# A hybrid decoder block on eight cores: the last two rows of the down product taken by halves of F, and the last stage's loads and operands placed between the halves

## The edit

In the second token half the weight blocks of the last two rows go in the order row 14 second half of F, row 15 second half, row 14 first half, row 15 first half, with both rows' banks open in between. Everything in the last stage that can lie over the second half of `aT` is laid there: the loaded operand of token half 1 (`uG[1][0:4]`), and the second and third gate weight buffers (`wp`). Three of the four loads of that operand and the second gate weight load are issued once the second halves are done. `gate_sums(0)` moves from row 14 to row 11, `gate_sums(1)` to row 14; `gate_operands` is split into single operations, each with its own count of `s_guc`, which are spread over the end of the down product and units 0 and 1. The embedding `pTb` is loaded in two halves, after the down product. `wd` and `ext` change places in both token halves.

```diff
-        wd = [at(o, [128, 22, 128], BF16) for o in (144, 172, 150)]
+        wd = [[at(o, [128, 22, 128], BF16) for o in oo] for oo in ((172, 144, 150), (172, 150, 144))]
...
-        uG = [[at(o + 8 * i, [128, 8, 512], BF16) for i in range(7)] for o in (0, 100)]
+        uG = [[at(o, [128, 8, 512], BF16) for o in oo] for oo in ((0, 8, 16, 24, 32, 40, 48), (100, 108, 116, 124, 56, 64, 72))]
...
-        wp = [at(o, [128, 18, 256], BF16) for o in (156, 56, 89)]
-        eG = [[at(o, [128, 8, 128], BF16) for o in oo] for oo in ((169, 178, 98), (172, 174, 176))]
-        pTb = at(65, [128, 2, S], BF16)
+        wp = [at(o, [128, 18, 256], BF16) for o in (156, 132, 141)]
+        eG = [[at(o, [128, 8, 128], BF16) for o in oo] for oo in ((169, 178, 154), (172, 174, 176))]
+        pTb = at(80, [128, 2, S], BF16)
...
-        h3 = [at(73 + 4 * i, [128, HT], F32) for i in range(4)]
+        h3 = [at(o, [128, HT], F32) for o in (150, 88, 92, 96)]
...
+        DOWN = [[(n, half) for n in range(16) for half in range(2)],
+                [(n, half) for n in range(14) for half in range(2)] + [(14, 1), (15, 1), (14, 0), (15, 0)]]
+        GOPS = ([(0, v, part) for part in range(2) for v in (5, 2, 1, 6, 7)] + [(0, 'E', 0)] + [(1, v, 0) for v in (5, 2, 1)]
+                + [(1, v, 1) for v in (5, 2, 1)] + [(1, v, part) for part in range(2) for v in (6, 7)])
+        guc = {op: i + 1 for i, op in enumerate(GOPS)}
...
-                for n in range(16):
+                for q, (n, half) in enumerate(DOWN[hf]):
...
+                    first = (n, 1 - half) not in DOWN[hf][:q]
...
-                    settle(bb[0])
-                    settle(bb[1])
-                    for f in range(NF):
-                        q = 2 * n + f // 22
-                        if f % 22 == 0:
-                            w.wait_ge(*wd_ready(hf, q))
-                        w.wait_ge(s_a, 4 * (hf * 22 + f // 2 + 1))
+                    if first:
+                        settle(bb[0])
+                        settle(bb[1])
+                    w.wait_ge(*wd_ready(hf, q))
+                    for f in range(22):
+                        w.wait_ge(s_a, 4 * (hf * 22 + (22 * half + f) // 2 + 1))
                         for t in range(2):
-                            mm = pe.matmul(ps[bb[t]], lhsT=wd[q % 3][:, f % 22, :], rhs=aT[:, f, t * 512:t * 512 + 512],
-                                           start=f == 0, stop=f == NF - 1)
-                            if f == NF - 1:
+                            mm = pe.matmul(ps[bb[t]], lhsT=wd[hf][q % 3][:, f, :], rhs=aT[:, 22 * half + f, t * 512:t * 512 + 512],
+                                           start=first and f == 0, stop=not first and f == 21)
+                            if f == 21 and not first:
                                 mm.then_inc(s_dn, 1)
...
-                        if f == 21:
-                            mm.then_inc(s_wdh, 1)
+                    if first:
+                        mm.then_inc(s_wdh, 1)
...
-            def gate_operands(hf, part):
+            def operand(hf, v, part):
                 w.wait_ge(d_v[2 * hf + part], 64)
-                a11, a21, a12, a22, V1, V2, V5 = [v[:, 4 * part:4 * part + 4, :] for v in uG[hf]]
-                dve.tensor_tensor(out=V1, in0=a11, in1=a22, op=ALU.add)
-                dve.tensor_tensor(out=V2, in0=a21, in1=a22, op=ALU.add)
-                dve.tensor_tensor(out=V5, in0=a11, in1=a12, op=ALU.add).then_inc(s_guc, 1)
-                w.wait_ge(s_guc, 4 * hf + 2 * part + 1)
-                dve.tensor_tensor(out=a21, in0=a21, in1=a11, op=ALU.subtract)
-                dve.tensor_tensor(out=a12, in0=a12, in1=a22, op=ALU.subtract).then_inc(s_guc, 1)
+                a11, a21, a12, a22, V1, V2, V5 = [u[:, 4 * part:4 * part + 4, :] for u in uG[hf]]
+                if v > 5:
+                    w.wait_ge(s_guc, guc[hf, 1, part])
+                elif hf == 1:
+                    w.wait_ge(s_dn, 64)
+                o, a, b, f = {1: (V1, a11, a22, ALU.add), 2: (V2, a21, a22, ALU.add), 5: (V5, a11, a12, ALU.add),
+                              6: (a21, a21, a11, ALU.subtract), 7: (a12, a12, a22, ALU.subtract)}[v]
+                dve.tensor_tensor(out=o, in0=a, in1=b, op=f).then_inc(s_guc, 1)
...
-                    if hf == 1 and n == 14:
+                    if hf == 1 and n == 11:
                         gate_sums(0)
                     if hf == 1 and n in (12, 13):
-                        gate_operands(0, n - 12)
+                        for v in (5, 2, 1, 6, 7):
+                            operand(0, v, n - 12)
+                    if hf == 1 and n == 14:
+                        gate_sums(1)
+                    if hf == 1 and n == 15:
+                        gate_e2()
+                        operand(1, 5, 0)
...
+            operand(1, 2, 0)
+            operand(1, 1, 0)
+
...
                 if i == 1:
-                    gate_operands(1, 0)
-                if i in (0, 3):
-                    gate_sums_a(1 if i == 0 else 2)
+                    operand(1, 2, 1)
+                    operand(1, 1, 1)
+                if i == 3:
+                    gate_sums_a(2)
...
                 gated(i, 4, 1)
-                if i in (0, 3):
-                    gate_sums_b(1 if i == 0 else 2)
+                if i == 3:
+                    gate_sums_b(2)
...
                 if i == 1:
-                    gate_operands(1, 1)
+                    operand(1, 6, 0)
+                    operand(1, 7, 0)
                 times(i, 3, 0, 2, 1)
                 times(i, 4, 1, 1, 2)
...
+                if i == 0:
+                    operand(1, 5, 1)
+                if i == 1:
+                    operand(1, 6, 1)
+                    operand(1, 7, 1)
...
+                    if hf == 1 and n == 14:
+                        w.wait_ge(s_wdh, 32)
+                        load_gate(1)
...
+                    if hf == 1 and n == 14:
+                        w.wait_ge(s_wdh, 32)
+                        for gk in (0, 2, 1):
+                            load_v(1, gk)
+                    if hf == 1 and n == 15:
+                        w.wait_ge(s_dn, 64)
+                        sp.dma_start(out=pTb[:, :, 0:HT], in_=pnbuf[:, :, 0:HT]).then_inc(d_pn, 16)
+                        for f in (1, 0):
+                            load_h3(0, f)
...
-                    if hf == 1 and n == 14:
-                        w.wait_ge(s_wdh, 32)
-                        for f in range(2):
-                            load_h3(0, f)
-                        sp.dma_start(out=pTb, in_=pnbuf).then_inc(d_pn, 16)
...
-            w.wait_ge(s_dn, 64)
-            for gk in (0, 2, 1, 3):
-                load_v(1, gk)
+            load_v(1, 3)
+            sp.dma_start(out=pTb[:, :, HT:S], in_=pnbuf[:, :, HT:S]).then_inc(d_pn, 16)
```

More of the change, by code:

```diff
@@ L528, in build_nc @@
         wd_ready = lambda hf, q: (d_wd[q % 3], 16 * (hf * WC[q % 3] + q // 3 + 1))
+        ext_of = lambda hf, blk: ext[(blk + hf) % 2]
+        DOWN = [[(n, half) for n in range(16) for half in range(2)],
[3 more added lines that the diff above has]
+        guc = {op: i + 1 for i, op in enumerate(GOPS)}
         set_of = lambda hf, blk: bufs[1 if hf == 1 and blk < 4 else 0]
@@ L790, in seven_block @@
                 sb, gi = sb_of(hf, blk), hf * 22 + blk // 2
-                W, E = raw[blk % 3], ext[blk % 2]
+                W, E = raw[blk % 3], ext_of(hf, blk)
                 P, Q, X, Y = [4 * (blk % 2) + i for i in range(4)]
@@ L833, in tensor @@
                         seven_block(hf, blk)
-                for n in range(16):
+                for q, (n, half) in enumerate(DOWN[hf]):
                     di = hf * 16 + n
                     bb = ((0, 1), (2, 3), (4, 5), (6, 7))[n % 4]
-                    if hf == 1 and n == 8:
+                    first = (n, 1 - half) not in DOWN[hf][:q]
+                    if hf == 1 and n == 8 and half == 0:
                         w.wait_ge(d_acc, 32)
                         v_sums(0, 4)
-                    settle(bb[0])
-                    settle(bb[1])
-                    for f in range(NF):
-                        q = 2 * n + f // 22
-                        if f % 22 == 0:
-                            w.wait_ge(*wd_ready(hf, q))
-                        w.wait_ge(s_a, 4 * (hf * 22 + f // 2 + 1))
+                    if first:
[4 more added lines that the diff above has]
+                        w.wait_ge(s_a, 4 * (hf * 22 + (22 * half + f) // 2 + 1))
                         for t in range(2):
-                            mm = pe.matmul(ps[bb[t]], lhsT=wd[q % 3][:, f % 22, :], rhs=aT[:, f, t * 512:t * 512 + 512],
-                                           start=f == 0, stop=f == NF - 1)
-                            if f == NF - 1:
+                            mm = pe.matmul(ps[bb[t]], lhsT=wd[hf][q % 3][:, f, :], rhs=aT[:, 22 * half + f, t * 512:t * 512 + 512],
+                                           start=first and f == 0, stop=not first and f == 21)
```

(59 more changed lines are left out.)

## What the kernel has to compute

```python
h = h + jnp.concatenate([ya, yd], axis=-1) @ w_out          # attention, D_MODEL = 2048, SEQ = 2048
# ---- SwiGLU channel mixer ----
u2 = rms_norm(h, g_ffn)
h = h + (jax.nn.silu(u2 @ w_gate) * (u2 @ w_up)) @ w_down   # D_FF = 5632
# ---- per-layer input embedding ----
gate = jax.nn.sigmoid(rms_norm(h, g_ple) @ w_ple_gate)      # 2048 x 2048
h = h + gate * rms_norm(p @ w_ple_proj, g_ple_out)          # p: SEQ x 256
```

## Where the time went without the edit

| what | value |
| --- | --- |
| time, median of 3 | 3140.48 us (3139.95 to 3141.42) |
| the profiled execution's own time | 3137.82 us |
| its span on the slowest core (core 3) | 3136.3 us (cores 3127.0 to 3136.3) |
| PE busy | 3021.9 us, 96% |
| DVE, ACT, POOL busy | 51%, 35%, 25% |
| chain that ended last | PE 89%, DVE 5%, issue 3%, ACT 2% |
| granted clock of the cores, mean | 0.993 to 0.997 |

### Its profile

The page is one execution under the profiler, slowest core; times in us unless marked ns, Lnnn a source line. Parts: engine busy times, 40 slices in busy tenths (PEclk is TensorE's granted clock), DMA queues, the critical chain, the costliest instruction groups (busy, mean ns, idle before and its releaser), DMA issues.

```text
span 3136.3 us, 49236 instructions; the slowest of 8 cores (3127.0 to 3136.3 us)
## 1 busy us (share of the span) xinstructions
PE 3021.9 (96%) x16972; PEld 1505.8 (48%) x16972; DVE 1600.0 (51%) x2469; ACT 1088.6 (35%) x1952; POOL 784.1 (25%) x704
## 2 busy tenths in 40 slices
PE   4889899999999999999999999999999999999898
PEld 2445566666555444444444444444444444444343
DVE  6767655555563214766665223255666550003765
ACT  4676666666675222122222111122222221111222
POOL 4522200000001331122222111222222221111676
PEclk9999999999999999999999999999999999999999
DMA  7231345455594787545454456644444435555553
GB/s 204 92 65 36 69 79 89 79 82 76 101 156 157 205 186 197 123 82 93 81 94 81 154 168 187 185 87 91 85 91 84 92 77 170 176 171 154 202 203 144
DMA packets 99857, 388.19 MB, mean 124 GB/s; under 512 B 10176, under 2 KB 26816, under 8 KB 82976
## 3 DMA queue, kind: packets, MB, share of 16 engines
q0 software_dynamic: 33344, 209.14, 34.7%
q1 hardware_dynamic: 66272, 175.90, 17.4%
HBM read 469.35 MB, written 101.19 MB: 182 GB/s over the span
## 4 chain that ended last, share of the span: by engine, by line
PE 89%; DVE 5%; issue 3%; ACT 2%; DMA 1%; POOL 0%; DVEq 0%; ACTq 0%; SPq 0%; POOLq 0%
PE psall L796 32%; PE psall L848 19%; PE psall L609 7%; PE psall L744 7%; PE psall L863 6%; PE psall L694 4%; PE psall L675 3%; PE psall L629 3%; PE psall L776 3%; DVE arena L1159 1%; DMA arena<-xT 1%; PE psall L871 1%; DVE arena L1206 1%; PE psall L640 1%; PE psall L618 1%
## 5 line engine op out<-in xcount | busy, mean ns | idle before, releaser
L796 PE MATMUL psall<-arena 128*128 128x512 bf16 x4592 | 991.6, 379 | 0.6 <-ACT arena L1019 0.6
L796 PEld LDWEIGHTS psall<-arena 128*128 128x128 bf16 x4592 | 449.2, 98 | 542.7 <-issue 1.2
L848 PE MATMUL psall<-arena 128*128 128x512 bf16 x2816 | 608.3, 379 | 0.0
L609 PE MATMUL psall<-arena 128*128 128x512 bf16 x1600 | 479.5, 383 | 7.5 <-DVE arena L1159 6.3
L848 PEld LDWEIGHTS psall<-arena 128*128 128x128 bf16 x2816 | 275.6, 98 | 332.5 <-issue 0.6
L1019 ACT ACTIVATE arena<-psall 128x512 f32<-128x512 f32 x246 | 146.7, 597 | 663.8 <-PE psall L796 660.1
L974 ACT ACTIVATE arena<-psall 128x512 bf16<-128x512 f32 (+3 forms) x640 | 318.6, 533 | 146.1 <-PE psall L675 76.7
L1443 DVE TENSOR_TENSOR arena<-psall,arena 128x512 f32<-128x512 f32 x64 | 41.2, 686 | 476.8 <-PE psall L848 476.8
L694 PE MATMUL psall<-arena 128*128 128x129 bf16 x2176 | 226.2, 220 | 8.0 <-DVE arena L1231 6.1
L1068 ACT ACTIVATE arena<-arena,cstt 128x1024 bf16<-128x1024 f32 x32 | 36.7, 1148 | 551.0 <-DVE arena L1443 551.0
L675 PE MATMUL psall<-arena 128*128 128x512 bf16 (+3 forms) x640 | 221.2, 347 | 6.9 <-ACT arena L974 4.5
(11 more groups left out here) (181 smaller groups left out, 3481.2 us busy)
## 6 DMA issues: line engine op xcount, KB each, us to landing
arena<-hbuf SPq DMA_DIRECT2D x96, 512.0 KB, 6.8
arena<-w_gate POOLq DMA_DIRECT2D x44, 1024.0 KB, 7.9
arena<-w_up POOLq DMA_DIRECT2D x44, 1024.0 KB, 8.0
arena<-wdbuf POOLq DMA_DIRECT2D x64, 704.0 KB, 4.7
hbuf<-arena SPq DMA_DIRECT2D x64, 512.0 KB, 4.7
wdbuf<-w_down POOLq DMA_DIRECT2D x32, 704.0 KB, 11.8
arena<-w_in POOLq DMA_DIRECT2D x17, 1024.0 KB, 11.4
arena<-xT SPq DMA_DIRECT2D x16, 1024.0 KB, 9.7
```

The costliest lines, as they stand in the source:

```text
L609: mm = pe.matmul(ps[b], lhsT=wB[wi % 3][:, k, c0:c0 + 128], rhs=uT[:, k, tc * 512:tc * 512 + 512], start=k == 0, stop=k == 15)
L796: mm = pe.matmul(ps[bank], lhsT=weights[:, k0 + k, c0:c0 + 128], rhs=u[:, k, :], start=first and k == 0, stop=done and k == 7, skip_group_ ...
L848: mm = pe.matmul(ps[bb[t]], lhsT=wd[q % 3][:, f % 22, :], rhs=aT[:, f, t * 512:t * 512 + 512], start=f == 0, stop=f == NF - 1)
```

## Timing with the edit

The kernel needs nearly the same time, 0.26% less.

| what | value |
| --- | --- |
| ratio of the times, after to before | 0.9974, 95% interval 0.9962 to 0.9986 |
| that is, from 3140.48 us | 3132.3 us, 8.2 us less (4.4 to 11.9) |
| the profiled execution's own time | 3134.36 us, span 3132.5 us on core 3 |
| from the first matmul of unit 0 to the first projection of unit 2, core 3 | 50.6 us before, 43.9 us after |
| the same over all eight cores | 49.3 to 50.9 us before, 43.1 to 44.0 us after |

The plain median of 20 executions after the change, 3234.8 us, counts many in which one die ran at a lower clock whatever the kernel; the ratio leaves those out on both sides.

What follows compares the result with a forecast made beforehand. TensorE was taken to bound both stages; of 11.6 us to be won, 1 us of wait left and 1 us at the start leave about 9.6 us, from 3140.5 to about 3131. Predicted 3130.8 us, 8 in 10 within 3127.5 to 3136.5.

Steps and rivals of the forecast that it cites:

- The stop of 9.1 us as the thing to be won: TensorE's one stop where the two stages join, before unit 2, for the `times` behind ten operand sums on VectorE: 9.1 us.
- The clock as part of the prize, 2.5 us: After the stop TensorE's granted clock is 0.82; the 12 matmuls missing in 14 us are worth about 2.5 us.
- Six of the ten sums move to places where VectorE or TensorE has room: Token half 1's sums: six moved are worth 7.3 to 13.7 us; four stay ahead of that `times`, leaving 1 us wait.
- A sum at 1.22 us, or at 2.29 beside GpSimd's work and transfers: Time of one operand sum on VectorE: 1.22 us, or 2.29 where it runs beside GpSimd's work and transfers.
- 1 us lost at the start, because the second weight block might come last: Stage start: if the second gate weight block lands last, row 15 is late and ScalarE's 0.6 us wait grows; 1 us taken.
- The strongest way to the other side, early transfers that crowd each other until the second weight block's sums are late: Those sums end some 5 us after the down product, row 15 through unit 0 slip; about 3143 us; slower had chance 0.07.

## Review

### Why the prediction was right in its direction and its range, and which of its sizes were off

The measured gain comes from one thing: six of the ten operand sums no longer stand on VectorE ahead of the `times` that empties a projection bank (where TensorE puts the small projections) for unit 2 of the last stage, and TensorE's stop there, 9.1 us with a lowered clock behind it, went down to 1.8 us at the full clock. Two runs show it from both sides. With the sums put back into unit 1 and all else kept as changed, the stop was 9.1 us again and the kernel took 0.9995 of the time before. With the sums spread over units 0 and 1 but the last two rows of the down product whole and the operand loaded, as before, only after them, VectorE stood 6.9 us waiting for the operand, TensorE stopped for 5.6 us between units 0 and 1, and the kernel took 1.0001 of the time before. Taking the last two rows by halves of F brings the data early, the order on VectorE makes use of them, and either alone, as it was run, brought nothing measurable.

Point by point:

- **The stop of 9.1 us as the thing to be won: right.** It is the same 9.1 us on all eight cores before the change, and gone on all eight after it. The stretch around it, from the last stage's first matmul to unit 2's first projection, went from 50.6 to 43.9 us on the slowest core.
- **The clock as part of the prize, 2.5 us: right.** Before, TensorE did nothing for 9.1 us, and the 40 matmuls behind the stop took 11.3 us, at a granted clock of 0.77 up to unit 2's first projection; between 2.4 GHz at 1.00 and the lower level of 1.2 GHz that is a mixture. At 216 ns they take 8.6 us, 2.7 us less. After, no stop is longer than 1.8 us, the granted clock is 1.00, and these 40 matmuls, in three pieces, keep TensorE busy for 8.9 us. Of the gain of 6.6 us in the stretch, waits give 4.5 us (9.7 less 5.2); the other 2.1 us go with the clock, less a few tenths for the added stops themselves (8 matmuls take 1.89 us ahead of a stop and 1.73 in an unbroken row).
- **"Six of the ten sums move to places where VectorE or TensorE has room", with 1 us of wait left: the step that was mis-sized.** The waits that stay behind are 3.8 us for VectorE and 0.8 us for ScalarE beyond the 0.6 us that were there before, 4.6 us in place of 1. The four sums ahead of that `times` end late by 1.8 us, not 1. And the last two, which I had counted as out of the way, are not. Beside them GpSimd's addition takes 2.25 us in place of 1.27, and the snapshot that ScalarE makes behind it reaches TensorE 0.8 us late. They also sit ahead of the addition that finishes unit 1, and from there a chain goes over GpSimd, ScalarE and VectorE to the next bank that TensorE needs, 1.8 us late. With all six sums of unit 1 left out, TensorE's waits fell to 1.4 us and the stretch to 39.6 us, so these six still cost 4.3 us (3.8 us on the average of the eight cores).
- **A sum at 1.22 us, or at 2.29 beside GpSimd's work and transfers: right in the numbers, but only GpSimd counts.** In the changed kernel the six sums took 4.18, 2.34 and 4.03 us by pairs. The first and the third pair ran beside GpSimd, busy 4.08 of 4.10 and 2.91 of 3.90 us; the middle pair ran with GpSimd idle and the DMA engines fully busy at 394 GB/s, and was the fast one. With all sums back in unit 1, five took 8.97 us, with GpSimd busy for all of the first 4.70 us and 2.00 of the next 4.00; the other five, with GpSimd idle, took 5.95 us. So it is GpSimd that slows the sums, not the transfers. The Trainium skill, "SBUF — State Buffer", section "Who interferes with whom", says the same: a VectorE instruction with two inputs in SBUF contends with a GpSimd instruction that reads SBUF, while DMA never contends with a compute engine; the numbers here agree with both halves.
- **1 us lost at the start, because the second weight block might come last: not lost.** Its sums began 10.2 us after its load was issued, right behind row 14's addition and 8 us ahead of the stage's start; the wait for ScalarE at the start is 0.6 us as before. This 1 us hid part of the wait that was taken too small.
- **The strongest way to the other side, early transfers that crowd each other until the second weight block's sums are late: did not come, but crowding can undo the gain by another path.** With the last quarter of the operand loaded early too (from rows 4 to 7 in place of 12 to 15), these sums waited only 0.4 us for their block. But the queue held eight loads ahead of the store of row 14's residual, the store landed 12.4 us after its issue in place of 7.8 us, ScalarE waited 5.2 us for it, TensorE 5.9 us, and the gain was gone (0.9996 of the time before). That was so on the slowest core and, with shorter waits, on two others; the time is that of the slowest. In the changed kernel the store lands at about 2893.9 us (issue at 2886.1 plus 7.8) and ScalarE wants its buffers at 2896.0, a margin of 2.0 us; over the eight cores it is 1.5 to 4.1 us. The prediction did not count this store.

The sum then reads: 12.6 us of the stretch before were lost (50.6 less the 38.0 that its matmuls need); the change wins 6.6 of them, the six sums in unit 1 keep 4.3, and 1.7 are small waits around. Forecast were 9.6 us. The ratio's 8.2 us (4.4 to 11.9) holds both numbers; the profile, which is finer here, says 6.6. The miss of 3 us is the wait left, 3.6 us more than forecast, partly made up by the 1 us at the start that was not lost; the last 0.4 us were not separated. That the ratio's middle value comes within 1.5 us of the forecast time is in part luck. Averaged over the eight cores, the span was 3134.1 us before (21 executions, taken later, with the experiments) and 3128.0 us after (10 executions), 6.1 us less, which is nearer to the profile's number.

### What to carry to other kernels

When an engine that is only half busy still stops the busiest one, look at what stands in its program order ahead of the instruction that frees the buffer; an earlier load and a new order may be worth nothing singly and all of the gain together. Follow each moved instruction to the next buffer that hangs on it, over all the engines of the chain, before calling its new place free. And count what else stands in the queue behind loads that are brought forward: a store there may guard a buffer that is needed at once.

### What the runs showed of the hardware

- A sum of two 128x2048 bf16 operands, both in on-chip memory, takes 1.2 us on VectorE with GpSimd idle, and 2.1 to 2.3 us (2.29, 2.29 and 2.11 in the kernel before) while GpSimd's two-input additions of 128x512 f32 run. GpSimd pays too, 4.5 us for two additions that otherwise take 2.5 us. In the kernel before, the sum that started 0.02 us ahead of those additions still took 1.22 us; it looks as if the two engines took turns by whole instructions, which no run tested.
- One stop of 9.1 us lowered TensorE's granted clock to 0.77 in the 11 us behind it (0.79 with the sums put back); by core, the 40 matmuls behind the same stop took 10.1 to 11.7 us, where they take 8.6 at the full clock. Four stops of 0.3 to 1.8 us within 20 us left the clock at 1.00. With the last quarter loaded early, the stop of 5.9 us lowered it too, to 0.66 over the next 7.8 us: the next 16 matmuls took 6.24 us, where they take 3.61 us at the full clock.
- A store of 512 KB landed 5.7 to 7.8 us after its issue behind six loads of 512 KB on the SP queue, and 8.6 to 12.4 us behind eight (the eight cores of the changed kernel, and of the one with the last quarter loaded early).
